# Panel-major weights, transposed caches from the host and two-pair key stores in a hybrid encoder layer

## The chip, the cores and the metric

One Trainium2 chip, all 8 cores; each core runs the same program on its own sequence of the batch, with its own copy of the weights. There is no traffic between cores. The metric is the device time in microseconds of the slowest core. TensorE, VectorE, ScalarE and GpSimd are written PE, DVE, ACT and POOL as in the profile; SP is SyncE, which only issues transfers here.

## What is computed

One encoder layer over a prompt of 4096 tokens and a sample of 64 tokens per core, width 1024, plus an output norm. Matmuls take bf16 operands and accumulate in f32; every argument and result is f32.

```python
n = RMSNorm(x)
[u|B|C|c_q|c_kv|k_rope|a_conv|a_mla] = n @ w_in              # 1024 x 5920
y_a = (B * conv3_causal(C * u)) @ w_conv_out
y_b = MLA(c_q, c_kv, k_rope) @ w_mla_out                     # 16 heads, keys 64+32, values 64, chunk-causal
x  += (sigmoid(a_conv) * y_a + sigmoid(a_mla) * y_b) @ w_mix_out
x  += MemCrossAttn(RMSNorm(x), mem)                          # 4 heads, 256 memory tokens
x  += relu(RMSNorm(x) @ w_up)^2 @ w_down
y   = RMSNorm_final(x)
```

The 64 sample tokens attend to 1024 cached latents (`cache_ckv`, 1024 x 256), the cached rotary keys (`cache_krope`, 1024 x 32) and, in the memory attention, to cached memory keys and values (256 x 1024 each). The prompt's memory keys and values are computed from `mem_prompt`.

## The kernel before

**Order.** `plan()` runs on the host. It lists steps with planned costs; each engine's block then walks the same list and does its part of each step. So the order on every engine is fixed in advance, and only the waits on semaphores move in time. All small matmul groups go through three PSUM banks in rotation (`psC`; `c_full` counts filled banks, `c_free` emptied ones).

**First stage, about 0 to 757 us.** The tokens go by in 33 subtiles of 128 rows (one of 64 rows for the sample, then 32 for the prompt, four to a tile of 512). A subtile is normed and transposed (`nrm_a`, `xn`, `nrm_b`), projected to the latents (`part_a`, `lat`, `part_b`), and while the next tile's subtiles run, the tile before is expanded in four `fill` groups: two `q_nope`, two `k_pair` (one pair of heads each), one `q_rope` and one `v_sub` per group. The results go to HBM: normed tokens `nsc`, queries `qscn` and `qscr`, keys `knsc`, values `vsc`, latents `nckv_p`.

**Keys.** DVE copies a `k_pair` result from PSUM to `KNP[n % 2]` (line 1463), and SP stores each pair by itself, 128 x 512 bf16, to `knsc` (line 1790), 64 stores in all. Before DVE writes `KNP[n % 2]` it waits until the store of pair n - 2 has landed. `QN` and `QR` are double-buffered as well, `QN` with two pairs of heads to a buffer and one store for both.

**Weights.** The f32 weights are read from HBM, converted to bf16 by POOL's transfers and written back to HBM as 50 panels (`convert`, line 1635): 28 half panels of 1024 x 256 (`wsh`) and 22 full ones of 1024 x 512 (`wsf`). A panel is stored as 128 rows of 2048 or 4096 elements, so each of its rows is put together from 8 pieces of 256 or 512 elements. A conversion waits for the one eight before it. `plan()` hands them out by planned time (`PACE1`), the rest when the second stage starts. The resident weights (`w_insub`, `w_uqn_sb`, `w_uqr_sb`, `w_uk_sb`, `w_uv_sb`) and the memory weights (`WM`) are cast on the way to SBUF in the same way.

**Sample.** Eight `past` steps transpose the cached latents and rotary keys: three transposes on PE (line 938), one copy on ACT (line 1261) and two on DVE (lines 1484, 1486) each. Then 16 heads follow (`samp_kv`, `samp_s`, `samp_o`), up to four such items to a subtile. `mem_sample` transposes the cached memory keys by 16 transposes on PE and two copies on DVE.

**Attention and second stage.** Attention of prompt tile t over its heads is woven into the work by credits. ACT issues its loads: keys `Kb<-knsc` (line 1313), values `Vb<-vsc` (1322), queries (1332, 1336). From 757 us on, `dense` runs over eight tiles with panels streamed through a ring of eight slots `wr` (line 1842); SP issues each panel's load when its slot is free and, in the first tile, when the panel has been converted. All eight tiles read all 50 panels.

Of the kernel before, what the change touches and what calls it, by code (L numbers as in the profile page):

```python
# [11 lines left out]
D = 1024  # L12
# [67 lines left out]
def plan():  # L80
# [201 lines left out]
    def fill(it, i, then=None):  # L282
        fr = MMC if it else 0.06
        g0 = None
        for pr in (2 * i, 2 * i + 1):
            g = take('g')
            put('q_nope', it=it, pr=pr, g=g, g0=g0, n=take('qn'), pb=at['pb'][it, nsubs(it) - 1])
            g0 = g
            if then is not None and pr % 2 == 0:
                lat(*then)  # L290
            yield 4 * fr
            if it > 0:
                put('k_pair', it=it, pr=pr, g=take('g'), n=take('kn'), pb=at['pb'][it, 3])
                yield 2 * fr
# [27 lines left out]
    def past(t):  # L322
        at['pb']['past', t] = take('g')
        put('past', t=t, ub=take('ub'), g=at['pb']['past', t])
        return 0.2

    def side_work():
        for t in range(8):
            yield past(t)
# [10 lines left out]
    def projections():  # L340
# [321 lines left out]
def build_program():  # L662
# [8 lines left out]
    def dint(name, shape):  # L671
# [3 lines left out]
    cckv = din("cckv", [PAST, 256]); ckr = din("ckr", [PAST, 32])  # L675
    cmk = din("cmk", [NMEM, D]); cmv = din("cmv", [NMEM, D]); memp = din("memp", [NMEM, D])
    w_in = din("w_in", [D, IN_COLS])
    w_conv_out = din("w_conv_out", [D, D]); g_q = din("g_q", [512]); w_uqn = din("w_uqn", [512, 1024])
    w_uqr = din("w_uqr", [512, 512])
    g_kv = din("g_kv", [256])  # L680
    w_uk = din("w_uk", [256, 1024]); w_uv = din("w_uv", [256, 1024])
    w_mla_out = din("w_mla_out", [D, D]); w_mix_out = din("w_mix_out", [D, D])
    w_qm = din("w_qm", [D, D]); w_km = din("w_km", [D, D]); w_vm = din("w_vm", [D, D]); w_om = din("w_om", [D, D])
    w_up = din("w_up", [D, DFF]); w_down = din("w_down", [DFF, D]); g_final = din("g_final", [D])
# [13 lines left out]
    half_src = dict(u=(w_in, 0), gb=(w_in, 1024), gc=(w_in, 2048), ac=(w_in, 3872), am=(w_in, 4896),  # L698
                    co=(w_conv_out, 0), mo=(w_mla_out, 0))

    def pan_src(name):
        m, i = name
        if m in half_src:
            src, c0 = half_src[m]
            return src[0:1024, c0 + 256 * i:c0 + 256 * i + 256]
        if m == 'up':
            return w_up[0:1024, 512 * i:512 * i + 512]
        if m == 'dn':
            return w_down[1024 * (i // 2):1024 * (i // 2) + 1024, 512 * (i % 2):512 * (i % 2) + 512]
        src = dict(mx=w_mix_out, qm=w_qm, om=w_om)[m]  # L710
        return src[0:1024, 512 * i:512 * i + 512]

    pan_dst = {}
    nh = sum(1 for n in PANELS if n[0] in HALF)
    wsh = dint("wsh", [nh, 128, 2048])
    wsf = dint("wsf", [len(PANELS) - nh, 128, 4096])
    ih = jf = 0
    for n in PANELS:
        if n[0] in HALF:
            pan_dst[n] = wsh[ih]  # L720
            ih += 1
        else:
            pan_dst[n] = wsf[jf]
            jf += 1
# [12 lines left out]
    pb_past = [st for st in steps if st['k'] == 'past'][-1]['g']  # L737
# [3 lines left out]
    with ExitStack() as gs:  # L741
# [74 lines left out]
        with ExitStack() as sA:  # L816
# [25 lines left out]
            KNP = [sa("knp%d" % i, [128, 512], BF16) for i in range(2)]  # L842
# [6 lines left out]
            with ExitStack() as sS:  # L849
# [3 lines left out]
                with ExitStack() as sP:  # L853
                    cckv_bf = sP.enter_context(nc.sbuf_tensor("cckv_bf", [128, 8, 256], BF16))
                PTs = [ss("PTs%d" % i, [128, 9, TS], BF16) for i in range(2)]
                Os = ss("Os", [64, D], BF16)
                ckr_pad = ss("ckr_pad", [128, 8, 96], BF16)
# [5 lines left out]
            mb = sa("mb", [128, 2, D], BF16)  # L863
# [45 lines left out]
        def stage_end(w):  # L909
# [12 lines left out]
            for b in range(2):  # L922
                w.wait_ge(v_st[b], 64)
                w.wait_ge(qn_st[b], 4 * tot['qn'])
                w.wait_ge(qr_st[b], 8 * tot['qr'])
                w.wait_ge(kn_st[b], 8 * tot['kn'])
            w.wait_ge(memo_st, 32)
            w.wait_ge(cmv_ld, 16)
# [5 lines left out]
        def _(pe):  # L934
# [21 lines left out]
            for st in steps:  # L956
# [49 lines left out]
                elif k == 'past':  # L1006
                    t, g = st['t'], st['g']
                    w.wait_ge(past_ld, 32)
                    pb = bank(g)[:, :].bitcast(BF16)
                    for c in range(2):  # L1010
                        tr(pb[:, c * 128:(c + 1) * 128], cckv_bf[:, t, c * 128:(c + 1) * 128], 128)
                    tr(pb[0:96, 256:384], ckr_pad[:, t, :], 128, c_full[g % NC])
                elif k == 'samp_kv':
                    h, g0 = st['h'], st['g']
                    w.wait_ge(*cfree(st['pb']))
# [47 lines left out]
                elif k == 'mem_sample':  # L1063
                    w.wait_ge(cmk_ld, 16)
                    for s in range(2):
                        g = st['g'] + s
                        pb = bank(g)[:, :].bitcast(BF16)
                        for c in range(8):
                            tr(pb[:, c * 128:(c + 1) * 128], mb[:, s, c * 128:(c + 1) * 128], 128,
                               c_full[g % NC] if c == 7 else None)  # L1070
# [113 lines left out]
        def _(act):  # L1184
# [25 lines left out]
            for st in steps:  # L1210
# [47 lines left out]
                elif k == 'past':  # L1258
                    t, g = st['t'], st['g']
                    w.wait_ge(*cfull(g))  # L1260
                    act.copy(out=KsB[1][64:96, t * 128:(t + 1) * 128],
                             in_=psC[g % NC][:, :].bitcast(BF16)[64:96, 256:384]).then_inc(cq_rdy, 1)
# [124 lines left out]
        def _(dve):  # L1387
            w = Once(dve)
            dve.memset(ckr_pad[:], 0.0)
# [13 lines left out]
            for st in steps:  # L1403
# [55 lines left out]
                elif k == 'k_pair':  # L1459
                    g, n = st['g'], st['n']  # L1460
                    w.wait_ge(*cfull(g))
                    w.wait_ge(kn_st[n % 2], 16 * (n // 2))
                    dve.tensor_copy(out=KNP[n % 2][:, :], in_=psC[g % NC][:, :]).then_inc(c_free[g % NC], 1)
# [16 lines left out]
                elif k == 'past':  # L1480
                    t, g = st['t'], st['g']
                    pb = psC[g % NC][:, :].bitcast(BF16)
                    w.wait_ge(cq_rdy, st['ub'] + 1)
                    dve.tensor_copy(out=ckvT_s[:, :, t * 128:(t + 1) * 128],
                                    in_=pb[:, 0:256].rearrange("p (c t) -> p c t", c=2))
                    dve.tensor_copy(out=KsB[0][64:96, t * 128:(t + 1) * 128],
                                    in_=pb[64:96, 256:384]).then_inc(c_free[g % NC], 1)
# [24 lines left out]
                elif k == 'mem_sample':  # L1512
                    for s in range(2):
                        g = st['g'] + s
                        w.wait_ge(*cfull(g))
                        dve.tensor_copy(out=memKTs[:, :, s * 128:(s + 1) * 128],
# [433 lines left out]
```

## Time and profile before

| what | value |
|---|---|
| runs shown, median (lowest to highest) | 3890.85 us (3890.46 to 3900.82) |
| profiled execution, device time | 3876.97 us |
| its span on the slowest core (core 7) | 3874.3 us |
| spans of the 8 cores | 3844.9 to 3874.3 us |
| PE busy | 3415.8 us (88%) |
| ACT, DVE, POOL busy | 49%, 30%, 14% |
| granted PE clock, mean of the core | 0.949 |

The page gives the busy time of each engine, the span in 40 slices, the transfer queues (q1 is what SP issues, q10 what ACT issues, q0 what POOL issues), the chain of work that ended last, and the costliest groups. The share of a transfer queue is the time that its packets took, over the time of 16 transfer engines; megabytes are counted as written, so a conversion from f32 to bf16 reads twice what its row says.

### The profile page before, as it was taken

The page shows a single profiled execution, that of the slowest core. Times are in us where ns is not written, and L with a number is a line of the kernel's source. Part 1 is how long each engine was busy: PE and PEld are TensorE (multiplying, and loading weights), DVE is VectorE, ACT ScalarE, POOL GpSimd, SP SyncE. Part 2 cuts the span into 40 slices and gives each one's busy share as a digit, 9 for nine tenths or more (in the row PEclk, how much of TensorE's full clock was granted, in tenths as well). Part 3 has the DMA queues.
Part 4 walks back from the last instruction along what each step waited for, and adds up shares of the span by engine and source line. Part 5 has one row for each costly group of instructions (what it writes and reads, how often), then busy time and mean ns, then how long its engine had stood idle before and what let it go on. Part 6 is the DMA issues. An engine that isn't in the chain of part 4 may idle for free.

```text
span 3874.3 us, 73337 instructions; the slowest of 8 cores (3844.9 to 3874.3 us)
## 1 busy us (share of the span) xinstructions
PE 3415.8 (88%) x24503; PEld 1744.6 (45%) x24503; DVE 1169.0 (30%) x2184; ACT 1910.2 (49%) x4027; POOL 531.6 (14%) x637
## 2 busy tenths in 40 slices
PE   4757877578899999999999999999999999899988
PEld 2334434234445454544454444445444545454433
DVE  3433543141222422242224222322232132313222
ACT  3434655334645555455545555565445555655231
POOL 2211222101022001100110011002100200020111
PEclk8877888799899999999999999999999999999999
DMA  9965899999334543554345434633453455344323
GB/s 179 153 108 117 173 210 174 176 202 183 106 100 133 178 154 107 149 194 138 106 151 181 149 112 145 197 121 131 163 159 124 135 173 161 107 146 167 125 98 120
DMA packets 287831, 572.17 MB, mean 148 GB/s; under 512 B 34144, under 2 KB 203808, under 8 KB 259816
## 3 DMA queue, kind: packets, MB, share of 16 engines
q1 hardware_dynamic: 125408, 430.83, 34.6%
q0 software_dynamic: 61712, 47.96, 10.6%
q10 hardware_dynamic: 100352, 88.69, 10.1%
q8 instruction: 212, 3.47, 0.4%
q14 instruction: 147, 1.20, 0.1%
HBM read 544.95 MB, written 108.16 MB: 169 GB/s over the span
## 4 chain that ended last, share of the span: by engine, by line
PE 71%; DMA 10%; ACT 7%; issue 5%; DVE 5%; ACTq 2%; SPq 0%; DVEq 0%; POOL 0%; POOLq 0%
PE ps L952 53%; PE ps L1102 11%; PE ps L1113 6%; DMA knsc<-knp 4%; DMA Vb<-vsc 3%; ACT junkC L1203 2%; ACT PT L1304 1%; PE ps L938 1%; DMA Kb<-knsc 1%; DVE XTm L1596 1%; ACTq L1336 1%; DMA xt<-x_p 0%; DMA gkv_b<-g_kv 0%; DVE hid L1616 0%; ACT tmpf L1382 0%
## 5 line engine op out<-in xcount | busy, mean ns | idle before, releaser
L1304 ACT ACTIVATE PT<-ps 128x512 bf16<-128x512 f32 (+3 forms) x2304 | 1181.3, 564 | 818.5 <-PE ps L1113 587.7
L1102 PE MATMUL ps<-Qb,Kb 96*128 96x512 bf16 (+4 forms) x2304 | 821.1, 376 | 122.8 <-ACT PT L1304 89.7
L952 PE MATMUL ps<-wr,hid 128*128 128x512 bf16 x3072 | 717.6, 381 | 5.5 <-DVE hid L1616 2.6
L1113 PEld LDWEIGHTS ps<-Vb,PT 128*128 128x128 bf16 x8448 | 536.4, 100 | 400.6 <-issue 73.2
L1113 PE MATMUL ps<-Vb,PT 128*128 128x65 bf16 x8448 | 640.3, 196 | 35.8 <-DMA Vb<-vsc 34.2
L952 PE MATMUL ps<-nT_p,wr 128*128 128x512 bf16 x2560 | 615.8, 385 | 24.5 <-DMA wr<-wsh 21.8
L952 PE MATMUL ps<-hT_p,wr 128*128 128x512 bf16 x2560 | 591.6, 382 | 3.3 <-DVE hT_p L1608 3.2
L1709 POOL TENSOR_TENSOR hid<-tmpf 128x512 bf16<-128x512 f32 x256 | 265.9, 1039 | 1363.3 <-ACT tmpf L1374 1339.4
L1596 DVE TENSOR_TENSOR XTm<-ps,XTm 128x512 f32<-128x512 f32 x320 | 218.9, 690 | 716.6 <-PE ps L952 716.6
L952 PEld LDWEIGHTS ps<-wr,hid 128*128 128x128 bf16 x3072 | 281.4, 98 | 304.6 <-issue 13.2
L1102 PEld LDWEIGHTS ps<-Qb,Kb 96*128 96x128 bf16 (+1 forms) x2304 | 229.4, 100 | 286.3 <-issue 157.4
L952 PEld LDWEIGHTS ps<-hT_p,wr 128*128 128x128 bf16 x2560 | 238.6, 98 | 265.3 <-issue 12.2
L952 PEld LDWEIGHTS ps<-nT_p,wr 128*128 128x128 bf16 x2560 | 233.0, 99 | 267.7 <-issue 38.9
L1374 ACT ACTIVATE tmpf<-ps 128x512 f32<-128x512 f32 (+1 forms) x288 | 159.6, 557 | 281.4 <-PE ps L952 280.9
L1702 POOL TENSOR_TENSOR hid<-tmpf 128x512 bf16<-128x512 f32 x64 | 81.0, 1265 | 1336.8 <-DVE tmpf L1580 1336.8
L1580 DVE SCALAR_TENSOR_TENSOR tmpf<-tmpf,ps 128x512 f32<-128x512 f32 (+1 forms) x144 | 91.6, 636 | 467.9 <-PE ps L952 459.7
L1203 ACT ACTIVATE junkC<-XTm 128x1024 bf16<-128x1024 f32 x96 | 101.4, 1057 | 177.4 <-DVE XTm L1596 127.4
L1350 ACT ACTIVATE tmpf<-ps 128x512 f32<-128x512 f32 (+1 forms) x144 | 80.1, 556 | 172.0 <-PE ps L952 171.9
L1540 DVE RECIPROCAL RC<-ps 128x4 f32<-128x4 f32 x128 | 22.9, 179 | 359.1 <-PE ps L1113 357.8
L952 PE MATMUL ps<-wT_p,wr 128*128 128x512 bf16 x512 | 121.0, 379 | 1.2 <-DVE wT_p L1574 1.2
L952 PE MATMUL ps<-hid,wr 128*128 128x512 bf16 x512 | 121.6, 380 | 0.0
L952 PE MATMUL ps<-w_insub,nT 128*128 128x288 bf16 (+1 forms) x512 | 114.4, 385 | 6.7 <-DVE cqn L1438 3.7
(192 smaller groups left out, 2546.1 us busy)
## 6 DMA issues: line engine op xcount, KB each, us to landing
wr<-wsf SPq DMA_DIRECT2D x176, 1024.0 KB, 5.3
wr<-wsh SPq DMA_DIRECT2D x224, 512.0 KB, 5.1
xt<-x_p SPq DMA_DIRECT2D x32, 512.0 KB, 11.3
XTm<-x_p SPq DMA_DIRECT2D x32, 512.0 KB, 9.1
y_p<-XTm SPq DMA_DIRECT2D x32, 512.0 KB, 2.7
wsh<-w_in POOLq DMA_DIRECT2D x20, 512.0 KB, 15.6
vsc<-vt SPq DMA_DIRECT2D x8, 1040.0 KB, 10.7
Vb<-vsc ACTq DMA_DIRECT2D x16, 520.0 KB, 6.3
```

The source lines that it names most:

```text
L938: i = pe.transpose(out, in_, ident[0:n, 0:n])
L952: i = pe.matmul(out, lhsT=lhs(kc), rhs=rhs(kc), start=kc == 0, stop=kc == n - 1)
L1102: pe.matmul(psS[a % 3][:, c0:512], lhsT=Kb[H % 2][0:kk, it['kt'] * 128:(it['kt'] + 1) * 128], rhs=Qb[P % 2][0:kk, H % 2, c0:512], start=Tr ...
L1113: i = pe.matmul(psAcc[H % 2][:, qs * 65:qs * 65 + 65], lhsT=PT[pv % 4][:, qs * 128:(qs + 1) * 128], rhs=Vb[H % 2][:, it['kt'], :], start=i ...
L1203: step2(act.activation(out=junk[0:np_, :], in_=x_ap, func=AF.Square, bias=0.0, scale=1.0 / 32.0, accum_out=STAT[0:np_, c:c + 1]))
L1304: act.activation(out=PT[a % 4][:, c0:512], in_=psS[a % 3][:, c0:512], func=AF.Exp, bias=0.0, scale=ATTN_SCALE).then_inc(p_rdy, 1)
L1350: act.activation(out=TMP[st['m'] % NTMP][:, 0:n], in_=psC[g % NC][:, 0:n], func=AF.Tanh, bias=0.0, scale=0.5).then_inc(c_free[g % NC], 1)
L1374: act.activation(out=TMP[st['m'] % NTMP][:, 0:n], in_=psC[g % NC][:, 0:n], func=AF.Relu, bias=0.0, scale=1.0).then_inc(c_free[g % NC], 1)
L1580: dve.scalar_tensor_tensor(out=th[:, 0:n], in0=th[:, 0:n], scalar=1.0, in1=psC[g % NC][:, 0:n], op0=ALU.add, op1=ALU.mult).then_inc(c_free ...
L1596: dve.tensor_tensor(out=xs, in0=psC[g % NC][0:n, :], in1=xs, op=ALU.add).then_inc(c_free[g % NC], 1)
L1702: pool.tensor_tensor(out=ACTS[p]['mT'][:, st['i'], 0:n], in0=TMP[st['m0'] % NTMP][:, 0:n], in1=TMP[st['m1'] % NTMP][:, 0:n], op=ALU.add).t ...
L1709: pool.tensor_tensor(out=HH[p][st['G'] % 2][:, st['c'], 0:n], in0=rt[:, 0:n], in1=rt[:, 0:n], op=ALU.mult).then_inc(h_rdy, 1)
```

## The change

1. The host lays out every converted weight by panel, so that source and destination of a conversion are both one flat block; the same for the resident and the memory weights.
2. The host transposes the cached latents, rotary keys and memory keys. They are loaded straight to where they are used. The eight `past` steps, the `mem_sample` step and their buffers are gone; `samp_kv` waits for the loads instead. The load of `memKTs` stands behind those of `WM` and not ahead of them.
3. `KNP` holds two pairs to a buffer (two buffers still), and SP stores both with one transfer of 256 KB: 32 stores. DVE waits for the store of two groups before.

The core of the diff (the declarations of the arguments, the freed buffers and the host's reordering of arrays are left out):

```diff
     def samp_kv(h):
-        put('samp_kv', h=h, g=take('g', 5), pb=at['pb']['past', 7])
+        put('samp_kv', h=h, g=take('g', 5), pb=at['pb'][0, 0])
...
     def side_work():
-        for t in range(8):
-            yield past(t)
         for h in range(NH):
...
-                if it == 8 and s == 1:
-                    at['su'] = take('g', 2)
-                    put('mem_sample', g=at['su'])
-                    yield 1.5
...
-            KNP = [sa("knp%d" % i, [128, 512], BF16) for i in range(2)]
+            KNP = [sa("knp%d" % i, [128, 2, 512], BF16) for i in range(2)]
...
                 elif k == 'samp_kv':
                     h, g0 = st['h'], st['g']
+                    w.wait_ge(past_ld, 48)
                     w.wait_ge(*cfree(st['pb']))
...
                     nk = 4 * (t + 1)
-                    w.wait_ge(kn_st[0], 64 * (t + 1))
-                    w.wait_ge(kn_st[1], 64 * (t + 1))
+                    w.wait_ge(kn_st[0], 32 * (t + 1))
+                    w.wait_ge(kn_st[1], 32 * (t + 1))
...
                     w.wait_ge(*cfull(g))
-                    w.wait_ge(kn_st[n % 2], 16 * (n // 2))
-                    dve.tensor_copy(out=KNP[n % 2][:, :], in_=psC[g % NC][:, :]).then_inc(c_free[g % NC], 1)
+                    w.wait_ge(kn_st[n // 2 % 2], 16 * (n // 4))
+                    dve.tensor_copy(out=KNP[n // 2 % 2][:, n % 2, :], in_=psC[g % NC][:, :]).then_inc(c_free[g % NC], 1)
...
                 n = PANELS[i]
-                pool.dma_start(out=pan_dst[n].rearrange("p (kc c) -> p kc c", kc=8),
-                               in_=pan_src(n).rearrange("(kc p) c -> p kc c", p=128)).then_inc(cv_st[i % 8], 16)
+                pool.dma_start(out=pan_dst[n], in_=pan_src[n]).then_inc(cv_st[i % 8], 16)
...
                 pool.dma_start(out=w_insub[:, 4 * hf:4 * hf + 4, :],
-                               in_=w_in[512 * hf:512 * hf + 512, 3072:3872].rearrange("(kc p) c -> p kc c", p=128)
+                               in_=wsub_h[:, 3200 * hf:3200 * hf + 3200].rearrange("p (kc c) -> p kc c", kc=4)
                                ).then_inc(win_ld, 16)
...
-            w.wait_ge(init_dve, 1)
-            pool.dma_start(out=cckv_bf[:], in_=cckv.rearrange("(t p) c -> p t c", p=128)).then_inc(past_ld, 16)
-            pool.dma_start(out=ckr_pad[:, :, 64:96], in_=ckr.rearrange("(t p) c -> p t c", p=128)).then_inc(past_ld, 16)
+            pool.dma_start(out=ckvT_s[:, :, 0:PAST], in_=cckvT_h.rearrange("p (c t) -> p c t", c=2)).then_inc(past_ld, 16)
+            for i in range(2):
+                pool.dma_start(out=KsB[i][64:96, 0:PAST], in_=ckrT_h).then_inc(past_ld, 16)
...
-                    pool.dma_start(out=mb[:], in_=cmk.rearrange("(s p) d -> p s d", p=128)).then_inc(cmk_ld, 16)
                     for hf in range(2):
                         pool.dma_start(out=WM[hf][:],
-                                       in_=w_km[:, hf * 512:hf * 512 + 512].rearrange("(kc p) c -> p kc c", p=128)
-                                       ).then_inc(wm_ld[hf], 16)
+                                       in_=w_km[hf].rearrange("p (kc c) -> p kc c", kc=8)).then_inc(wm_ld[hf], 16)
+                    pool.dma_start(out=memKTs[:], in_=cmkT_h.rearrange("p (c t) -> p c t", c=8)).then_inc(cmk_ld, 16)
...
                 elif k == 'k_pair':
-                    it, pr, n = st['it'], st['pr'], st['n']
-                    w.wait_ge(*cfree(st['g']))
-                    sp.dma_start(out=knsc[pr][:, (it - 1) * 512:it * 512], in_=KNP[n % 2][:, :]).then_inc(kn_st[n % 2], 16)
+                    it, pr, b = st['it'], st['pr'], st['n'] // 2 % 2
+                    if pr % 2:
+                        w.wait_ge(*cfree(st['g0']))
+                        w.wait_ge(*cfree(st['g']))
+                        sp.dma_start(out=knsc[pr - 1:pr + 1, :, (it - 1) * 512:it * 512].rearrange("c p t -> p c t"),
+                                     in_=KNP[b][:, :, :]).then_inc(kn_st[b], 16)
```

## Rows read from the trace of the kernel before

**Rows 1.** The page's chain that ended last, by line:

```profile
PE ps L952 53%; PE ps L1102 11%; PE ps L1113 6%; DMA knsc<-knp 4%; DMA Vb<-vsc 3%; ACT junkC L1203 2%; ACT PT L1304 1%; PE ps L938 1%; DMA Kb<-knsc 1%; DVE XTm L1596 1%; ACTq L1336 1%; DMA xt<-x_p 0%; DMA gkv_b<-g_kv 0%; DVE hid L1616 0%; ACT tmpf L1382 0%
```

**Rows 2.** By stretch: length, busy PE, PEld, DVE, ACT, POOL, PE clock, DMA share, GB/s:

```profile
200.00:475.00 275.00, 200.14 (x1589) 113.39 (x1590) 111.56 (x265) 136.81 (x343) 47.23 (x77) 0.79 0.66 132
975.00:3800.00 2825.00, 2672.20 (x18934) 1346.53 (x18933) 784.46 (x1307) 1465.52 (x2946) 332.37 (x332) 0.98 0.44 142
```

**Rows 3.** Busy time by stretch, same columns, around the end of the first stage.

```profile
475.00:541.00 66.00, 52.42 (x414) 28.85 (x411) 38.83 (x81) 43.34 (x113) 23.08 (x34) 0.97 1.04 210
541.00:650.00 109.00, 73.62 (x485) 39.17 (x483) 40.36 (x84) 46.08 (x114) 21.91 (x35) 0.80 1.07 187
650.00:757.00 107.00, 74.32 (x507) 36.37 (x505) 27.33 (x57) 48.57 (x96) 22.29 (x23) 0.87 1.01 172
757.00:775.00 18.00, 0.00 (x0) 0.00 (x0) 0.36 (x3) 0.00 (x0) 6.00 (x7) 0.56 1.00 186
775.00:950.00 175.00, 139.85 (x1252) 74.95 (x1253) 56.86 (x156) 65.92 (x145) 11.71 (x15) 0.93 1.00 193
```

**Rows 4.** The chain in order of time, 475 to 775 us: start, us, what.

```profile
531.20 25.15 DMA knsc<-knp
...
759.33 15.69 DMA wr<-wsh
```

**Rows 5.** The tile `knp`: its waits (us, times), who waited, landing times.

```profile
  DMA knsc<-knp: 89.4, 18
...
  PE ps L952: 59.9, 16
...
DMA to landing us min/median/max: 1.8/9.4/25.2
```

**Rows 6.** Transfer queues in 0 to 200 us: packets, MB, share.

```profile
q0 software_dynamic: 16448, 10.73, 47.3%
```

**Rows 7.** Transfer queues in 200 to 475 us.

```profile
q0 software_dynamic: 13720, 6.92, 23.0%
```

**Rows 8.** Transfer queues in 475 to 775 us.

```profile
q0 software_dynamic: 20571, 19.25, 53.6%
q1 hardware_dynamic: 18422, 30.04, 37.7%
q10 hardware_dynamic: 7941, 6.43, 12.0%
```

**Rows 9.** Queues and transfers (count, KB each, us to landing) in 775 to 975 us.

```profile
q0 software_dynamic: 10973, 11.06, 46.8%
...
Vb<-vsc ACTq DMA_DIRECT2D x7, 195.0 KB, 22.7
```

**Rows 10.** Waits in 775 to 975 us, for the values' load.

```profile
PE ps L1113 <- DMA Vb<-vsc: 21.0, 4, 9.1
```

**Rows 11.** Queue and transfers in 1000 to 3800 us.

```profile
q1 hardware_dynamic: 67910, 325.28, 33.7%
...
wr<-wsh SPq DMA_DIRECT2D x196, 512.0 KB, 4.9
...
Vb<-vsc ACTq DMA_DIRECT2D x16, 520.0 KB, 6.3
```

**Rows 12.** Line 1484, a `past` copy on DVE: min/median/max ns, first and last start.

```profile
L1484 DVE COPY ckvT_s<-ps x8: 281/292/292, 82.6 to 101.2; 128x256 bf16<-128x256 bf16 x8
```

**Rows 13.** The chain in order of time, start of the run.

```profile
5.04 17.36 DMA gkv_b<-g_kv
23.40 17.38 DMA xt<-x_p
...
63.41 14.29 DMA qsn_s<-qn
```

**Rows 14.** All transfers by size and landing time; this one is issued at 9.6 us.

```profile
ckr_pad<-ckr POOLq DMA_DIRECT2D x1, 64.0 KB, 55.0
```

**Rows 15.** POOL in order of time at the start of the second stage.

```profile
758.59 1.82 POOL L1635 DMA_DIRECT2D wsf<-w_up  x2
```

More of the change, by code:

```diff
@@ L292, in fill @@
             if it > 0:
-                put('k_pair', it=it, pr=pr, g=take('g'), n=take('kn'), pb=at['pb'][it, 3])
+                gk = take('g')
+                put('k_pair', it=it, pr=pr, g=gk, g0=k0, n=take('kn'), pb=at['pb'][it, 3])
+                k0 = gk
                 yield 2 * fr
@@ L674, in build_program @@
     x_p = din("x_p", [T, D]); x_s = din("x_s", [TS, D])
[L675 to L679, printed above, removed]
+    cckvT_h = din("cckvT_h", [128, 2 * PAST]); ckrT_h = din("ckrT_h", [32, PAST])
+    cmkT_h = din("cmkT_h", [128, 8 * NMEM]); cmv = din("cmv", [NMEM, D]); memp = din("memp", [NMEM, D])
+    nh = sum(1 for n in PANELS if n[0] in HALF)
+    wph = din("wph", [nh, 128, 2048]); wpf = din("wpf", [len(PANELS) - nh, 128, 4096])
+    wsub_h = din("wsub_h", [128, 8 * 800])
+    g_q = din("g_q", [512]); w_uqn = din("w_uqn", [128, 4 * 1024])
+    w_uqr = din("w_uqr", [128, 4 * 512])
     g_kv = din("g_kv", [256])
[L681 to L684, printed above, removed]
+    w_uk = din("w_uk", [128, 2 * 1024]); w_uv = din("w_uv", [128, 2 * 1024])
+    w_km = din("w_km", [2, 128, 8 * 512]); w_vm = din("w_vm", [2, 128, 8 * 512]); g_final = din("g_final", [D])
     identf = din("identf", [128, 128])
@@ L696, in build_program @@
     nconv_s = dout("nconv_s", [128, 16]); nckv_s = dout("nckv_s", [TS, 256]); nkr_s = dout("nkr_s", [TS, 32])
[L698 to L714, printed above, removed]
     wsh = dint("wsh", [nh, 128, 2048])
     wsf = dint("wsf", [len(PANELS) - nh, 128, 4096])
+    pan_src, pan_dst = {}, {}
     ih = jf = 0
@@ L1062, in _ @@
                            c_full[g % NC] if c == 7 else None)
[L1063 to L1070, printed above, removed]
                 elif k in ('mem_k', 'mem_v'):
@@ L1511, in _ @@
                         "p (c t) -> p c t", c=8)).then_inc(c_free[g % NC], 1)
[L1512 to L1516, printed above, removed]
-                                        in_=psC[g % NC][:, :].bitcast(BF16).rearrange("p (c t) -> p c t", c=8)
-                                        ).then_inc(c_free[g % NC], 1)
                 elif k == 'mem_k':
@@ L1920, in _prep, with rows, pan @@
     maskq = np.tile((col // 64 == 2 * row).astype(np.float32), (1, 2))
-    shared = dict(
-        w_in=f(w_in[0]), w_conv_out=f(w_conv_out[0]), g_q=f(g_q[0]),
-        w_uqn=w_uqn, w_uqr=w_uqr, g_kv=f(g_kv[0]), w_uk=w_uk, w_uv=w_uv, w_mla_out=f(w_mla_out[0]),
-        w_mix_out=f(w_mix_out[0]), w_qm=f(w_qm[0]),
-        w_km=f(w_km[0]), w_vm=f(w_vm[0]), w_om=f(w_om[0]), w_up=f(w_up[0]),
-        w_down=f(w_down[0]), g_final=f(g_final), identf=np.eye(128, dtype=np.float32), maskk_h=maskk, maskq_h=maskq,
+    def rows(a):
+        n, c = a.shape
+        return np.ascontiguousarray(a.reshape(n // 128, 128, c).transpose(1, 0, 2).reshape(128, n // 128 * c))
+    w_in0 = f(w_in[0])
+    half_src = dict(u=(w_in0, 0), gb=(w_in0, 1024), gc=(w_in0, 2048), ac=(w_in0, 3872), am=(w_in0, 4896),
+                    co=(f(w_conv_out[0]), 0), mo=(f(w_mla_out[0]), 0))
+    full_src = dict(mx=f(w_mix_out[0]), qm=f(w_qm[0]), om=f(w_om[0]), up=f(w_up[0]))
+    w_down0 = f(w_down[0])
+    def pan(m, i):
+        if m in half_src:
+            src, c0 = half_src[m]
+            return rows(src[:, c0 + 256 * i:c0 + 256 * i + 256])
+        if m == 'dn':
+            return rows(w_down0[1024 * (i // 2):1024 * (i // 2) + 1024, 512 * (i % 2):512 * (i % 2) + 512])
+        return rows(full_src[m][:, 512 * i:512 * i + 512])
+    halves = lambda a: np.stack([rows(a[:, 0:512]), rows(a[:, 512:1024])])
+    shared = dict(
+        wph=np.stack([pan(*n) for n in PANELS if n[0] in HALF]),
+        wpf=np.stack([pan(*n) for n in PANELS if n[0] not in HALF]),
+        wsub_h=rows(w_in0[:, 3072:3872]), g_q=f(g_q[0]),
+        w_uqn=rows(w_uqn), w_uqr=rows(w_uqr), g_kv=f(g_kv[0]), w_uk=rows(w_uk), w_uv=rows(w_uv),
+        w_km=halves(f(w_km[0])), w_vm=halves(f(w_vm[0])), g_final=f(g_final), identf=np.eye(128, dtype=np.float32), maskk_h=maskk, maskq_h=maskq,
         rt_tm=rt_tm, rt_c=rt_c, rt_s=rt_s,
```

52 lines of the change are left out of this document (11 added, 41 removed).

## The prediction

> **What bounds the kernel now.** I read the chain that ended last first. PE's own lines hold most of it, but two transfers stand high: the keys' store `knsc<-knp` and the values' load `Vb<-vsc` [rows 1]. The second view is the busy time by stretch. From 975 us on PE is busy 2672 of 2825 us at a clock of 0.98 with the transfer engines 44% busy, and from 200 to 475 us they are 66% busy [rows 2]. Between 475 and 950 us it is the other way round: the transfer engines are full (share 1.00 to 1.07) and PE is busy 340 of 475 us, its clock down to 0.80 in 541 to 650 us and 0.56 in the 18 us at the hand-over, where PE does nothing [rows 3]. So the 135 us of PE idle time there, plus a few at the start, are all that a change of transfers can win.
>
> The third view says through what PE is held. On the chain the store of the keys takes pieces such as 25 us, and the hand-over waits 15.7 us for the first panel [rows 4]. DVE sat 89.4 us (18 times) before it could write `KNP`, and PE 59.9 us behind those copies; a store landed in 9.4 us at the median and 25.2 at most [rows 5]. The fourth view is the queues. POOL's casting transfers (q0) hold 53.6% of the transfer engines in 475 to 775 us [rows 8] and 46.8% in 775 to 975 us [rows 9]. A burst of panel conversions is let go at about 757 us [rows 15].
>
> **The cost of a casting packet.** Share times length times 16 engines over packets gives: 0 to 200 us, 92 ns for 652 B written [rows 6]; 200 to 475 us, 74 ns for 504 B [rows 7]; 475 to 775 us, 125 ns for 936 B [rows 8]; 775 to 975 us, 136 ns for 1008 B [rows 9]. The counts fit one packet for each piece of 512 or 1024 B, 8 to a panel row. The change makes these pieces rows of 4 or 8 KB. What a long casting row costs no row shows, so I bound it. Least gain: a line through the second and the fourth of these points is 11 ns plus 124 ns per 1000 B; without the 11 ns, 136 falls to 125, or 8%. Most gain: SP's transfers in the steady stage, mostly panel rows of 4 and 8 KB, cost 0.337 x 2800 x 16 us over 325 MB = 46 ns per KB [rows 11]; for the 2016 B that a piece of 1008 B reads this is 94 ns, a gain of 31%, and 47 against 74 ns for a piece of 504 B, 37%. SP's mixed rows in the crowded stretch cost 60 ns per KB [rows 8], so 113 instead of 125 ns, 10%. The last is the nearest in place, but its rows average 1.6 KB; the steady rows are nearest in size. I take 22%, between the two.
>
> **Part 1, conversions in long rows.** q0 holds 0.536 x 300 = 161 us of full engine time in 475 to 775 us and 0.468 x 175 = 82 us up to 950 us, together 243 us. 22% is 53 us; the ends are 8% = 19 us and 37% = 90 us. Because the engines are full there, I count it one for one, as long as PE has idle time to give, and it has 135 us. At the hand-over the panel waits 15.7 us to land [rows 4] against 4.9 in the steady stage [rows 11]; I take half of the difference, 5 us, of 0 to 11. At the start three transfers stand on the chain with 49 us [rows 13] while q0 holds 47% [rows 6]; 22% of 47% of 49 is 5 us, ends 0 and 9. In 200 to 475 us the engines have room, so nothing is counted. POOL issues the same number of conversions as before, which costs nothing new. If the engines were not full from 475 us on, this part would be worth nothing but the start.
>
> **Part 2, transposes on the host.** Eight `past` steps go. One DVE copy of them is 0.29 us [rows 12]; a step has two on DVE, one on ACT and three transposes, one after the other, so about 0.3 to 0.9 us each, 2 to 7 us in all; they stand in the early stretch, where PE is not held by transfers. I take 5 us. `mem_sample` goes in a stretch that transfers bound: 0, and up to 3 us if that cover is gone. The new wait of `samp_kv` on the loads stands on PE, with every later matmul behind it; before, the last of those loads landed 55 us after 9.6 us [rows 14], that is at 65 us, and the first `past` copy ran at 82.6 us [rows 12], so the loads have 17 us to spare and the wait costs nothing. The load of `memKTs` is first wanted in the second stage, more than 200 us after its issue. Fewer fill steps also shift the rotation of the PSUM banks and the credits of attention by a little; I put that at 0, with 5 us either way.
>
> **Part 3, two pairs to a store.** DVE may now run almost two groups ahead of the landing of a store and not one. That should remove most of the 18 waits of DVE [rows 5], whose landings of 25 us at most are about two group times. But I count nothing for it by itself: with the engines at 1.00 to 1.07 [rows 3] the work that DVE no longer waits for waits for another transfer, unless the total falls. What it does is to let part 1 reach PE, and to push conversions behind the end of the stage. Its bounds are 0 and the 59.9 us of PE behind those copies [rows 5]. SP issues 32 transfers less; SP is never the last to be waited for there, so 0. A store of the first pair goes out later by the time of one group's second pair; the attention that reads it comes a tile later.
>
> **Sum.** 53 + 5 + 5 + 5 = 68 us. The profiled execution took 3877.0 us (span 3874.3 and 2.7 us around it), so 3809 us by its own measure. It lies 13.9 us under the median of the runs, so the median afterwards should be 3823 us.
>
> **Rules that speak against it.** In 475 to 775 us q0 writes 19.25 MB for which it reads twice as much, and q1 and q10 move 36.5 MB [rows 8]: about 94 MB over 300 us, some 310 GB/s of HBM traffic for one core; that is the highest traffic of the views I read. The Trainium skill, HBM Reference, Specifications, gives a pair of cores about 716 GB/s together, 358 each; if HBM is the limit at 310, length of rows brings nothing, and the sum would be that of the second rival below. What the trace says against it: a casting piece costs most per byte (74 ns for 504 B, 146 ns per 1000 B) in 200 to 475 us [rows 7], where the traffic is least (132 GB/s as counted [rows 2]), and 135 where it is high [rows 9]. The limit of a pair no run here shows.
>
> **The rivals.** *The waits go altogether.* If the steady cost per KB holds (37%, 90 us), the hand-over gets all of its 11, the start 9 and the `past` steps 7, it is 117 us: 3760 by the profiled execution, 3774 as a median. For it: two relieved resources, and PE's clock rises when it is kept busy (0.97 in 475 to 541 us against 0.80 just after [rows 3]). Against it: the crowded rows of q1.
>
> *Bytes, not packets.* The engines are bound by HBM traffic, which is unchanged. Then only the `past` steps and some of the start remain, about 8 us: 3883 as a median, no change to measure. For it: the high traffic above, and the slope of nearly 124 ns per 1000 B with only 11 ns a packet. Against it: short pieces cost more per byte even where traffic is low.
>
> *Long rows hold up the short loads.* A conversion's row now occupies a transfer engine for eight times as long in one piece, 8 x 125 ns = 1 us by today's cost. A load of the values brings 3 short rows to each of 8 partitions on an engine, 24 pieces, and already lands in 22.7 us beside the conversions [rows 9] against 6.3 us for more bytes later [rows 11]; PE has waited 21 us in 4 waits for it [rows 10]. If two in five short pieces find a long row ahead of them that they didn't before, 24 x 0.4 x 0.9 = 8.6 us are added to each such load. Over the 7 loads of that kind [rows 9] this is 60 us, and half as much again for the keys' loads, 90 us; 45 us of the forecast remain (35 of part 1 before 775 us, 10 at the start and from `past`). So 45 us slower: 3936. It decides where the delay reaches half of that, at a landing of `Vb` of about 27 us. The Trainium skill, DMA: Bandwidth & Descriptors, Queues, rings and completion order, says that a transfer engine takes turns between queues packet by packet and not byte by byte. That is the rule by which this would happen; no row before the change shows a long casting row.
>
> *The change doesn't do what it says*, because the flat copies are cut into the same short packets: then q0 has as many packets as before, and parts 2 and 3 alone bring 5 to 20 us, 3878 as a median.
>
> **Chances.** Forecast 0.50 (3823, its own range 3795 to 3865), waits gone altogether 0.20, bytes 0.10, long rows in the way 0.12, not as said 0.08. A measurement of this kernel can tell about 0.3%, 12 us, from no change, so faster means under 3879 us. Faster: 0.50 + 0.20 + half of "not as said" and a little of "bytes" = 0.76. Same: 0.12. Slower: 0.12. The range of 8 in 10 runs from 3765, where the second case with the bank shift ends, to 3888, which takes in "bytes" with its 5 us of shift, and leaves out the slow case and the tail below 3765.
>
> **What would show it.** q0 with far fewer packets and the same MB; the ns per KB written under 134 in 475 to 775 us, at about 104; no more `knp <- DMA knsc` waits on DVE; the stage's end (the first `wr` load) about 40 us earlier, at 715 to 725 us; PE's clock above 0.9 in 541 to 750 us; `Vb` landings in the first dense tile under 22 us; the steady stage after 975 us unchanged in length. Wrong would be: a transfer share still at 1 with the stage as long as before (bytes), or `Vb` landings above 27 us with PE waiting at line 1113 (long rows), or a new tight buffer (`QN`, `QR`, `VT`) in the place of `KNP`.

## The result, and the profile after

The change made the kernel slower by 0.8%: the ratio of its times to those of the kernel before is 1.008, with a 95% interval from 1.005 to 1.011. The undisturbed runs took 3918.5 and 3928.0 us against 3886.3 to 3900.8 before. The forecast was 3823, its range ended at 3888. In the other runs one or both dies ran slowed down, and such runs are left out here and below.

The profiled execution took 3918.5 us (span 3916.9), 42.6 us more of span than before. From the page, POOL's transfer queue over the whole run (packets, MB, share of 16 engines):

```profile
q0 software_dynamic: 4448, 48.03, 9.1%
```

POOL's casting queue q0 has 4448 packets where it had 61712, for the same 48.03 MB, and its share fell only from 10.6 to 9.1%. The queue in 200 to 475, 475 to 775 and 775 to 975 us, against [rows 7], [rows 8] and [rows 9]:

```profile
q0 software_dynamic: 432, 6.82, 19.7%
q0 software_dynamic: 1664, 19.40, 47.3%
q0 software_dynamic: 401, 8.91, 36.1%
```

By the prediction's working this is 127, 117 and 130 ns per 1000 B written, where it was 146, 134 and 135. So the number of packets fell to a fourteenth and the cost per byte by 4 to 13%: most of the cost goes by the byte.

Busy time by stretch (length, busy PE, PEld, DVE, ACT, POOL, PE clock, DMA share, GB/s), against [rows 2] and [rows 3]; the third line has no counterpart there, and before PE was busy 55.57 us in it:

```profile
541.00:650.00 109.00, 63.54 (x424) 32.91 (x425) 39.75 (x83) 44.65 (x112) 20.00 (x35) 0.81 0.97 182
650.00:757.00 107.00, 73.27 (x505) 37.01 (x503) 29.48 (x59) 47.02 (x95) 19.69 (x22) 0.85 0.93 178
757.00:850.00 93.00, 18.73 (x148) 10.07 (x147) 6.84 (x22) 10.86 (x23) 3.46 (x7) 0.57 0.96 168
975.00:3800.00 2825.00, 2666.57 (x19113) 1348.18 (x19112) 787.16 (x1318) 1476.42 (x2981) 320.44 (x322) 0.98 0.45 142
```

The loss has one main place. The first stage ends at 761 us, 4 us later than before, the steady stage is as it was, and in 757 to 850 us PE works 37 us less. The granted clock there is 0.57 at the mean, the lower of its two levels for most of the stretch, while PE had next to nothing to do. All cores have the gap (PE busy 18 to 37 us of the 93).

Not all of the gap is lost in the end. The first matmuls on a panel with `nT_p`, and later in the first dense tile with `hT_p`, before and after (the two times behind the durations are the first and the last start):

```profile
L952 PE MATMUL ps<-nT_p,wr x2560: 376/379/634, 775.4 to 3658.8; 128*128 128x512 bf16 x197
L952 PE MATMUL ps<-hT_p,wr x2560: 376/379/634, 1014.3 to 3832.9; 128*128 128x512 bf16 x197
...
L923 PE MATMUL ps<-nT_p,wr x2560: 376/379/634, 835.3 to 3702.6; 128*128 128x512 bf16 x197
L923 PE MATMUL ps<-hT_p,wr x2560: 376/379/634, 1056.6 to 3875.5; 128*128 128x512 bf16 x197
```

The second stage begins 60 us late, 18 us of this are regained in the first dense tile, when the burst of conversions is over (in 850 to 950 us the transfer engines' share is 0.58, before it was 0.99), and the 42 us that are left at 1056.6 us are the whole difference of the spans.

The chain in order of time, start of the run and 475 to 850 us (start, us, what), the transfers on it:

```profile
4.68 34.57 DMA gkv_b<-g_kv
...
472.73 14.88 DMA Kb<-knsc
529.13 35.88 DMA Vb<-vsc
601.07 25.30 DMA Vb<-vsc
673.05 32.41 DMA Kb<-knsc
744.80 10.77 DMA Kb<-knsc
762.05 72.88 another core or an unknown queue
```

The tile `wr` says what the last piece is: PE waits once, for the first panel of the second stage, where [rows 4] had 15.7 us.

```profile
  DMA wr<-wsh: 73.2, 1
```

At the start, `g_kv` lands after 34.6 us and not 17.4 [rows 13]. Between those two places `Kb` and `Vb` stand on the chain with up to 36 us, and the keys' store, which held pieces of it such as 25 us before [rows 4], is gone. The tile `knp`, against [rows 5]: DVE now waits only for PE, and no wait on the store is left.

```profile
its engine sat idle before it (us, times) until:
  PE ps L923: 98.7, 56
...
DMA to landing us min/median/max: 2.2/8.1/45.3
```

What holds the first panel is seen in the queues of the gap. SP's issues in order of time (start, us of the group, what), then POOL's:

```profile
761.28 0.33 SPq L1755 DMA_DIRECT2D wconv_c<-wconv_h  x1
761.67 2.04 SPq L1756 DMA_DIRECT2D halo_s<-cconv_h  x1
763.76 0.76 SPq L1761 DMA_DIRECT2D nT_p<-nsc  x1
764.63 46.17 SPq L1778 DMA_DIRECT2D wr<-wsh  x8
...
761.54 3.46 POOL L1571 DMA_DIRECT2D wsf<-wpf  x7 [13.74 <-issue]
```

and the packets of the two queues in 775 to 790, 790 to 805 and 805 to 820 us:

```profile
DMA packets 128, 1.58 MB, mean 105 GB/s; under 512 B 80, under 2 KB 80, under 8 KB 80
...
q0 software_dynamic: 64, 1.57, 94.4%
q1 hardware_dynamic: 64, 0.00, 0.5%
...
q0 software_dynamic: 79, 1.54, 90.4%
q1 hardware_dynamic: 80, 0.26, 8.4%
...
q0 software_dynamic: 62, 1.51, 79.2%
q1 hardware_dynamic: 63, 0.52, 13.8%
```

64 to 64, 79 to 80, 62 to 63: the transfer engines serve the queues turn for turn, one packet of each. Before the change the turns were as even, but a casting piece held about 1000 B. In 775 to 790 us of the kernel before:

```profile
q1 hardware_dynamic: 681, 2.47, 58.1%
q0 software_dynamic: 685, 0.69, 37.1%
```

How long are the pieces now? Of the 128 packets in the first of these stretches, 64 are rows of `halo_s` (64 B each); the page counts 80 under 512 B, so 16 of q0's are tiny too, and its other 48 carry 1.57 MB, 32.8 KB each, and take 0.944 x 15 x 16 / 48 = 4.7 us each. The trace's own packet records say the same for the whole burst, 762 to 835 us: q0 has 336 packets, 224 of 32 KB (4.4 us at the mean, 2.8 to 5.7) and 112 of 4 B (under 0.03 us), one of these for each engine and conversion. So a conversion of 1 MB is three turns of each engine, two of them long, and the seven conversions are 21 turns, 14 of them long, 62 us.

SP's queue brings first `halo_s`, then `nT_p`, then the first panel, 128 rows each, so 8 rows for each engine and a packet of 4 B behind each load: 26 turns to the last row of the panel. That is more than q0 has, and the panel is through only when q0 has run out, which is what the landings say: `halo_s` 37.8 us for 8 KB, `nT_p` 65.3, the panels 72.4 at the median. A row of 64 B costs there what a row of 8 KB costs, one turn. (The expectations below reckon with pieces of 16 KB and four turns to a conversion, an estimate that was off; the records show 32 KB and two long turns.)

The Trainium skill, DMA: Bandwidth & Descriptors, Queues, rings and completion order, says that an engine goes round its queues and drains one packet, typically about 9 to 17 descriptors, before it switches. The trace agrees with the round, 64 against 64, but not with the size: what passes in one turn here is a single row of 64 B, or the 8 rows of `halo_s` on each engine would have passed in one turn and not in 37.8 us.

### The profile page after: what moved, and what is told of

Its sections match the earlier page's. It is cut to its first block, busy times and chain, and to the rows that moved or that the text cites. A ratio compares the mean times of both kernels' runs of the same rounds, so it can differ in the third digit from the quotient of the medians.

```text
span 3916.9 us, 73144 instructions; the slowest of 8 cores (3875.1 to 3916.9 us)
## 1 busy us (share of the span) xinstructions
PE 3391.0 (87%) x24463; PEld 1735.8 (44%) x24463; DVE 1165.1 (30%) x2165; ACT 1905.4 (49%) x4019; POOL 511.5 (13%) x638
## 3 DMA queue, kind: packets, MB, share of 16 engines
q1 hardware_dynamic: 124896, 430.83, 33.6%
q0 software_dynamic: 4448, 48.03, 9.1%
## 4 chain that ended last, share of the span: by engine, by line
PE 72%; DMA 7%; ACT 7%; DVE 5%; issue 5%; ACTq 2%; another core or an unknown queue 2%; DVEq 0%; SPq 0%; POOL 0%; POOLq 0%
PE ps L923 54%; PE ps L1059 11%; PE ps L1070 6%; DMA Vb<-vsc 3%; DMA Kb<-knsc 2%; ACT junkC L1160 2%; ACT PT L1256 1%; PE ps L909 1%; DMA gkv_b<-g_kv 1%; ACTq L1288 1%; DVE XTm L1532 1%; ACTq L1265 0%; DMA xt<-x_p 0%; ACT tmpf L1334 0%
```

## The experiments

**One: only the panels back in short pieces.** Everything else is the changed kernel (the weights' old arrays come back with it, and aren't shown).

```diff
-                pool.dma_start(out=pan_dst[n], in_=pan_src[n]).then_inc(cv_st[i % 8], 16)
+                pool.dma_start(out=pan_dst[n].rearrange("p (kc c) -> p kc c", kc=8),
+                               in_=pan_src(n).rearrange("(kc p) c -> p kc c", p=128)).then_inc(cv_st[i % 8], 16)
```

> The changed kernel with the 50 panel conversions as they were before (8 pieces of 512 or 1024 B to a panel row, from the old weight arrays); transposed caches, long rows of the resident weights and the two-pair key stores stay. Theory A, the long conversion packets hold up the loads of the other queues: the hand-over gap of PE (72.9 us in the changed kernel, 17 us before) falls back to 15 to 25 us, values' loads in 541 to 757 us land in under 20 us again, and the time falls 50 to 90 us under the changed kernel's, to 3830 to 3870. Rival B, the key stores in pairs or the reordered steps cost the time and not the conversions: the gap stays above 60 us and the time near 3920.

Measured: 3858.8 to 3864.2 us, ratio to the kernel before 0.992 (0.988 to 0.995). The stretch 757 to 850 us, and the queues in 775 to 790:

```profile
757.00:850.00 93.00, 71.46 (x639) 38.75 (x640) 42.40 (x122) 32.32 (x71) 0.00 (x0) 0.90 1.01 207
...
q1 hardware_dynamic: 579, 2.11, 52.0%
q0 software_dynamic: 578, 0.58, 32.7%
```

Turn for turn again, but with 1000 B to q0's turn, so q1 gets 2.11 MB and not nothing. The panel's wait is 9.5 us. PE works 53 us more in this stretch than in the changed kernel, and the whole profiled execution is 59 us shorter (spans 3857.8 and 3916.9). The long pieces of the panels are the loss; the rest of the change is a gain. One sign told nothing: the values' loads in 541 to 757 us were expected under 20 us again, and they land after 18.8 us at the median, but after 16.4 in the changed kernel and before.

**Two: the same rows, but not joined.** The panels' source is padded by 64 elements a row, so that a piece ends with its row of 4 or 8 KB.

```diff
-            pan_src[n], pan_dst[n] = wpf[jf], wsf[jf]
+            pan_src[n], pan_dst[n] = wpf[jf][:, 0:4096], wsf[jf]
```

> The changed kernel with each panel's source rows padded by 64 elements, so that a conversion goes row by row (4 or 8 KB written per piece) and not in pieces of 16 KB. Theory A: the hold-up grows with the length of a piece, so the gap lies between, 20 to 50 us, and the time at 3860 to 3900. Rival C, the queue of POOL is favoured whatever its pieces, because it has eight conversions under way: gap and time as in the changed kernel, 70 us and 3920.

Measured: 3908.8 to 3915.0, ratio 1.005 (1.003 to 1.007). The burst is now 1008 packets, a row of 8 KB takes 1.0 us, `nT_p` lands after 30.6 us, and the chain has

```profile
770.96 39.94 DMA wr<-wsh
```

The first panel's wait lies between 9.5 us at 1000 B and 73 us at 32 KB, as the theory wants. All waits for panels together, 59.2 us, are more than the theory gave, and so is the time: pieces of 8 KB already lose most of what those of 32 KB lose (from 0.992, 1.3 of 1.6%). The length I had assumed in the prediction was thus no harmless one either.

Where it is lost shows when the profiled execution is divided at three points, each read on all 8 cores and averaged: SP's issue of the first panel, PE's first matmul on it, PE's first matmul with `hT_p`.

| kernel | first panel issued at, us | to PE's first matmul on it | from there to `hT_p` | from there to the end |
|---|---|---|---|---|
| before | 748 | 15 | 235 | 2861 |
| changed | 754 | 71 | 211 | 2860 |
| one, 1000 B | 738 | 12 | 235 | 2861 |
| two, 8 KB | 751 | 36 | 242 | 2860 |

At 32 KB PE waits out nearly the whole burst at one place, and gets 24 us back after it. At 8 KB the burst is 63 turns of each engine: the first panel comes through in the middle of it, the other panels still run beside the rest, and nothing is given back. The first stage too ends 13 us later than in experiment one.

**Three: two conversions under way and not eight.** It tells whether the depth of the backlog matters or the length of a turn.

```diff
-                if i >= 8:
-                    w.wait_ge(*converted(i - 8))
+                if i >= 2:
+                    w.wait_ge(*converted(i - 2))
```

> The changed kernel, but a conversion waits for the one two before it and not eight before, so the burst at the hand-over is two and not seven conversions. Theory A: with two conversions of 1 MB ahead at about 10 us each the gap falls to 20 to 35 us; the hold-ups of 25 to 36 us inside 530 to 757 us, where one or two are under way, stay. Time 3870 to 3890. If the burst is not what makes the gap, it stays above 60 us.

Measured: 3914.9 to 3935.0, ratio 1.009 (1.005 to 1.012); the wait for the first panel is 72.0 us, as long as without the cap. I had expected 20 to 35 us and a time of 3870 to 3890, so both missed. POOL's issues show why:

```profile
786.95 0.49 POOL L1571 DMA_DIRECT2D wsf<-wpf  x1 [12.94 <-DMA wsf<-wpf]
796.06 0.49 POOL L1571 DMA_DIRECT2D wsf<-wpf  x1 [8.62 <-DMA wsf<-wpf]
806.53 0.49 POOL L1571 DMA_DIRECT2D wsf<-wpf  x1 [9.98 <-DMA wsf<-wpf]
```

Each conversion is followed at once by the next, so q0 always has a piece ready for its turn. A cap on depth helps nothing as long as one is always queued.

**Four: one pair to a store, beside short pieces.** Experiment one with the old `KNP` (two tiles of one pair, 64 stores).

```diff
-            KNP = [sa("knp%d" % i, [128, 2, 512], BF16) for i in range(2)]
+            KNP = [sa("knp%d" % i, [128, 512], BF16) for i in range(2)]
```

> e1 with the key stores of one pair as before, so that only the transposed caches and the long rows of the resident weights are left of the change. Theory: the deeper key buffer is worth 10 to 40 us once the conversions are short, since DVE waited 89 us for it before; so this kernel is 10 to 40 us slower than e1, 3870 to 3890, and DVE waits 60 to 90 us for key stores. Rival: the transfer engines are full, so the depth only moves the wait, and e1 and this kernel lie within 5 us.

Measured: 3872.1 to 3892.6, ratio 0.997 (0.995 to 0.9995), so the two-pair store is worth 0.5%, some 20 us. The waits of DVE for the store, here and then in experiment one:

```profile
  DMA knsc<-knp: 104.2, 19
...
  DMA knsc<-knp: 20.3, 4
```

**Five: the burst held until the first panels are there.** In the changed kernel POOL waits for the eight first panels before the conversions behind them.

```diff
+                    for u in range(NU):
+                        w.wait_ge(w_ld[u], 16)
```

> The changed kernel, but at the hand-over POOL's remaining conversions wait until the first eight panels have landed in the ring. Turn theory: each transfer engine moves one piece of POOL's queue for one piece of SP's (64 to 64 and 62 to 63 packets in the gap of the changed kernel), so only what is queued at the same time counts. The gap of 72.9 us falls to 10 to 15 us (the landing of 5 MB with nothing beside it), the values' loads after it then meet the conversions and some time is lost again: 30 to 60 us under the changed kernel, 3865 to 3890. If instead the end of the first stage or its clock makes the loss, the time stays near 3920.

Measured: 3901.9 to 3913.9, ratio 1.008 (1.005 to 1.010): the gap is gone as expected, and the 30 to 60 us that this was to bring are not. The chain:

```profile
765.34 9.03 DMA wr<-wsh
781.93 21.96 DMA Vb<-vsc
817.43 50.10 another core or an unknown queue
967.85 33.77 DMA Vb<-vsc
```

The seven conversions now start at 787.6 us and hold the loads behind them: of the loads issued from 782 us on, `Vb` lands after up to 75.1 us, `Kb` after 64.5 at the median of two, and PE waits 50.3 us for one of these, the 50.10 us above. In the terms of the table above, 9 us pass to the first matmul and 269 from there to `hT_p`. Moved within this stretch, the long pieces only find another victim.

**Six: the small loads behind the panel.** `wconv_c` and `halo_s` are issued after `nT_p` and the first panels. It tests the account in turns: the panel then has only `nT_p` and itself, 16 rows for each engine and not 24.

> The changed kernel with the two small loads at the hand-over (128 rows of 96 B and 128 of 64 B, 16 turns on each engine) issued behind the normed tokens and the first panels. Turn theory: the first panel then stands behind 8 turns of the normed tokens and its own 8, not 32, at 2.6 us a turn (72.9 us over 28 conversion pieces of an engine): it lands after 35 to 50 us and not 73. If POOL's queue is simply served first, or bytes are shared, the small loads' place changes nothing and it lands after about 73 us.

Measured: on the slowest core the panel is there 41.4 us after its stage begins (SP at 762.7, PE at 804.2), as expected. PE's first matmul:

```profile
804.18 2.29 PE L923 MATMUL ps<-nT_p,wr 128*128 128x512 bf16 x5 [36.52 <-DMA wr<-wsh]
```

Over the eight cores it comes 28 to 65 us after the panel's issue, where the changed kernel has 65 to 73: early where `nT_p` lands ahead of the burst (after 11.2 us on the core shown), and at 65 us where it doesn't (34.8 us on core 4). So the order brings the panel forward, by how much depends on who comes first.

The time is 3925.6 and 3929.4 (ratio 1.013, 1.010 to 1.016; two runs only), no better, since `halo_s`, 8 KB, now lands 63.6 us after its issue and DVE's work on it becomes the late one (DVE waits 85.0 us for it). Here the order in the queue decided who waits, not how much.

**Seven: short pieces everywhere.** Experiment one, with the resident and the memory weights in their old layout too. Of the change only the transposed caches and the two-pair stores are left.

> e1 with the resident and the memory weights loaded in short pieces too, as before; what is left of the change is the transposed caches and the two-pair key stores. Turn theory: the load of g_kv at the start (128 rows of 1 KB, behind other small loads) lands in about 17 us again and not 34, so the first subtile starts 10 to 16 us earlier, and the time falls 8 to 16 us under e1's, ratio to before 0.988 to 0.990. Rival: the start is bound by bytes; it lands in 30 us still, and e1 and this kernel are alike.

Measured: 3849.3 to 3857.5, ratio 0.994 (0.991 to 0.996). The expected gain over experiment one (a ratio of 0.988 to 0.990) isn't there: by the ratios, each to the kernel before in its own session, the two are level. What is plain is the start: in experiment one `g_kv` still took 33.6 us, here

```profile
4.46 17.03 DMA gkv_b<-g_kv
```

and PE is busy 17.1 us of the first 50 against 6.9. The long pieces of the resident weights cost 17 us at the start. Most of it was regained later: the first stage ends at 746 us against 748. A likely reason, not shown, is that from 475 us on the stage is bound by transfers (share 1.04) and not by when it began.

**Eight: short pieces and the burst held.** Experiments seven and five together.

> e7 with the conversions of the hand-over held as in e5. Turn theory: the gap of about 15 us falls to about 10, the values' loads of the first dense tile meet the same conversions a little later; 0 to 8 us under e7.

Measured: 3844.1 to 3849.0, ratio 0.992 (0.990 to 0.995), some 6 us under experiment seven as expected. These are the lowest times of the study, 0.8% under the kernel before and by the two ratios 1.5% under the changed one; by its ratio the kernel is level with experiment one.

**Nine: long panels alone.** The kernel before with nothing but the panels' flat layout.

> The kernel before with the panels' flat conversions alone (pieces of 16 KB); resident weights, caches and key stores as before. Turn theory: the gap of PE at the hand-over is 60 to 75 us, the start is as before (g_kv lands in about 17 us), and since the key store is single the key waits shrink only as far as the transfer share falls; the time is 15 to 50 us above before, ratio 1.004 to 1.013. If the loss of the whole change came from its other parts together with the long pieces, the ratio is 1.000 or below.

Measured: 3953.8 and 3960.5, ratio 1.015 (1.008 to 1.021), just above the expected 1.013. The chain has

```profile
718.51 32.16 DMA knsc<-knp
782.43 17.97 DMA Vb<-vsc
804.69 66.37 another core or an unknown queue
```

and PE waits 69.9 us for panels. Here the first stage itself is slower: it ends at about 801 us, and not at 757. The single-pair stores land after up to 36.2 us and PE waits 77.8 us behind DVE's copies, against 59.9 before [rows 5]; that is 18 of the 44 us, and what made the rest is open. Long panels alone cost about 56 us; the rest of the change gave about half of that back.

**Ten and eleven: conversions earlier.** In 200 to 475 us the engines have room [rows 2], so an earlier pace (9.0 to 6.5) should move conversions out of the crowded stretch; ten on experiment seven, eleven on the changed kernel.

```diff
-PACE1 = 9.0
+PACE1 = 6.5
```

> e7 with the conversions handed out earlier (one per 6.5 us of planned work and not 9), so that all are issued in the first stage, more of them in 200 to 475 us, where the transfer engines are 77% busy, and none beside the first dense tile. Byte theory: from 475 to 950 us the kernel is bound by the total of transfers; moving about 12 MB of conversions forward frees the four holds of 19 to 29 us by the values' loads after the hand-over and costs some before 475 us: 15 to 40 us under e7. Rival: the early conversions hold up the first stage as much as they free the second, within 8 us of e7.

> The changed kernel with the conversions handed out in the same way earlier (6.5), so that the burst at the hand-over is gone and the long pieces stand beside the first stage alone. Turn theory: the gap of 72.9 us falls under 15 us and no conversion holds the values' loads after it; the holds inside the first stage stay or grow. 40 to 80 us under the changed kernel, 3840 to 3880, still no better than e10. If bytes alone counted and not pieces, it would match e10 within 8 us or beat it.

Measured: ten 3915.5 and 3924.0, which is 0.5% over the mean of the kernel before in the same session, where seven was 0.6% under it: some 43 us slower than seven. Eleven 3927.8 to 3973.6, ratio 1.012 (1.003 to 1.021). Both times missed. In ten q0 moves 10.61 MB in 200 to 475 us where seven moves 7.00, the first stage ends at 850 us and not at 746. In eleven the gap is gone (`wr` waits 5.9 us), but the chain inside the stage has

```profile
470.36 36.25 DMA Kb<-knsc
553.57 38.74 DMA Kb<-knsc
608.24 25.32 DMA Kb<-knsc
637.50 48.72 DMA Vb<-vsc
```

and the stage ends at 865 us. All 50 conversions now stand in the first stage in ten, where seven has 38, so the crowded stretch isn't relieved, as I had counted on: in 475 to 757 us q0 moves 18.96 MB in ten and 17.90 in seven. What is shown is that the first stage then ends some 100 us later, which is more than the second gets back. Whether the room in 200 to 475 us could be used alone is not shown, and a slower pace wasn't tried.

## Why the prediction was wrong

*What bounds the kernel* held in its place: the losses and gains all arise before PE's first matmul with `hT_p` in the first dense tile, and what follows takes 2858 to 2862 us, the mean of the eight cores, in every kernel of this document. What I read as the remedy was wrong.

*Part 1, long rows*, is the step that failed, twice. Its size: 22% per byte was forecast, 4 to 13% came. My lower end, 8% from the line through the points of [rows 7] and [rows 9], was near, and the value I took came from SP's rows, which cast nothing. Its sign: I counted freed engine time one for one. But a load waits not for the sum of all work, but for the turns ahead of it, and the change made q0's long turn 4.4 us. The hand-over, where I took 5 us off, got 57 us longer; the start, where I took 5 us off, 17 us longer. Undone for the panels alone, this brings the ratio from 1.008 to 0.992.

*The rival with the long rows in the way* was the true case, with a chance of 0.12 and a price of 3936 against 3918 to 3928. Its mechanism was right, its place and its numbers were not, and that the price came out near is luck. I put a piece at one row, 8 KB and 1 us, which is what the padded rows of experiment two take; the flat arguments are cut into pieces of 32 KB and 4.4 us. I looked for the loss at `Vb` in the first dense tile, where the landing is 5.8 us in 775 to 975 us and not 22.7 [rows 9], since by then the burst was over (one hold of 30.9 us comes later, at 975 us, beside conversions issued at 973.7 and 984.3 us). The loss came where loads of many short rows meet seven queued conversions [rows 15], which I had listed and not priced for it. What the chance lacked was the row that showed it: in the kernel before, q0 and q1 had 685 and 681 packets in the same 15 us, a turn for a turn. With that read, a piece that grows must delay the other queue, for as long as both have work.

*Bytes, not packets* was half true: the cost per byte fell by only 4 to 13%. Traffic wasn't shown to be its cause.

*Part 2* was not contradicted, and wasn't measured alone. The new wait of `samp_kv` appears nowhere among the waits, and the start is no slower without the `past` steps once the pieces are short. Parts 2 and 3 together are worth 0.6% in experiment seven, some 25 us, of which part 3 takes about 20.

*Part 3* was counted at 0 by itself, and measured about 20 us beside short pieces. That is inside its bounds of 0 and 59.9; the reason given for 0, that another transfer would be waited for anyway unless the total falls, was too strong, as the panels' conversions were those of the kernel before. Beside long pieces its waits vanish too, and others take their place (`Kb<-knsc` 41.0 us in 4 waits in 475 to 775 us).

*What would show it*: fewer packets, yes; 104 ns, no (117); no waits on the store, yes; stage end at 715 to 725, no (761); PE's clock above 0.9 in 541 to 750 us, no (0.81 and 0.85); steady stage unchanged, yes; `Vb` above 27 us with PE waiting, yes on the chain (35.9), though its median from 541 to 757 us did not rise (16.4 both times).

What stays open is how the 17 us lost at the start are nearly regained later, why the first stage ends 44 us later with long panels alone, and why more conversions in the first stage cost as much as they do.

## What to carry to other kernels

Before making the rows of a background transfer longer, count packets of both queues in a crowded window: if they are equal, each short row of the foreground pays for one piece of the background. The piece's duration times the rows that stand ahead on one engine (8 for a load of 128 rows) then estimates the new landing time, as long as the background has pieces left. Beside loads that an engine waits for, short pieces are a way to share. Where nothing else is waited for, long ones should cost less, by the 4 to 13% per byte, though no run here shows a kernel that gained by it. Order and depth of the queue here only chose who waits. And a cheaper background transfer is worth its saving only if its price is by the piece, which two stretches with different piece lengths show before anything is built.

## What the runs showed of the hardware

A casting copy between flat arrays in DRAM isn't issued by rows: one of 1 MB is 48 packets, 32 of 32 KB (4.4 us each in the burst) and 16 of 4 B; with the source rows padded apart it goes by rows of 8 KB, 1.0 us each. A casting piece costs 117 to 130 ns per 1000 B written in the changed kernel against 134 to 146 at 500 to 1000 B. An engine shared by two queues gives turns in equal number whatever their length: with 64 turns to each in 775 to 790 us, one queue held the engines for 94.4% of the time and the other for 0.5%. A packet of 4 B takes a turn like any other.
